# Mix steps of a two-layer hybrid decoder kernel in another order, and the compression copies shared by two engines

### What is the reference?

```python
for l in range(DEPTH):                                   # DEPTH = 2
    h = rms_norm(x, norm_mix[l]) * (1.0 + sc1) + sh1
    x = x + g1 * token_mixing(h, ...)
    h = rms_norm(x, norm_ffn[l]) * (1.0 + sc2) + sh2
    f = swiglu(h, ...) if l % 2 == 0 else moe_ffn(h, ...)
    x = x + g2 * f

def token_mixing(h, w_in, ...):
    ... = jnp.split(h @ w_in, points, axis=-1)           # one projection feeds all mixers
    # native sparse attention: compressed, selected and window scores of 8 heads
    kc = _compress(k_cmp, ...); vc = _compress(v_cmp, ...)   # silu(blocks @ w1) @ w2
    p = _masked_softmax(s, mask); o = p @ v              # times sigmoid(gate_logits)
    # retention: (q k^T * decay) v, normalised per head, times silu(g)
    # forgetting attention: causal softmax with a bias from the forget gates
    cum = jnp.cumsum(jax.nn.log_sigmoid(f_logit), axis=1)
    s = q @ k.T * scale + (cum_q - cum_k)
    merged = gates[0] * (o_nsa @ w_read_nsa) + gates[1] * (o_ret @ w_read_ret) \
           + gates[2] * (o_fox @ w_read_fox)
    return merged @ w_out
```

### What was edited?

- `SLOTS`: `f0` moves seven steps later; the second half of the forget gates is parted into `fl` (log sigmoid) and `f1` (running sums), also later. The turns of call 7 (`a1`, `a1b`) and the outputs of call 6 (`b1`, `b2`) trade places. `o:1` moves two steps later.
- Softmax scaling: before, the first part (t = 0) was scaled in the step of `e1` and the second in that of `b1` (or at the start of that of `b2`, for the calls in `LATE`). After, each is scaled in the step of its own exponentials.
- `k0`: the turned keys and values of the compression lay in one bank, and ScalarE made all eight copies to `kk`. Now they lie in two banks; ScalarE copies the keys and VectorE the values. Two memsets of VectorE go ahead of that.
- After the mix steps, the gate row is made after the last turns of `merged` and not before them, and read after them by VectorE.

```diff
--- before.py
+++ after.py
@@ -189,15 +189,15 @@
 SLOTS = """
 > w1 | > w1 | > w1 | > w1 | > w0 | d > w0 | > w0 | s > w0 | k0 > w2 | kw > w2 | kl > w2 | > w2 |
 > k1 | sg > k1 | > k1 | > k1 | > k1 | > k1 | > k1 | > k1 | > w8 | k2 > w8 | k3 d > w8 | a1:0 > w8 |
-s a2:0 > w3 | f0 a1:1 > w3 | e0:0 a2:1 > w3 | f1 a3:1 b1:0 e0:1 > w3 |
+s a2:0 > w3 | a1:1 > w3 | e0:0 a2:1 > w3 | a3:1 b1:0 e0:1 > w3 |
 b2:0 a1:2 d e1:1 > w4 | a2:2 b1:1 s > w4 | a3:2 b2:1 e0:2 > w4 | b3:1 d e1:2 > w4 |
-a1:3 > w5 | a2:3 b1:2 s > w5 | b2:2 e0:3 d > w5 | b3:2 a1:4 s > w5 |
+a1:3 f0 > w5 | a2:3 b1:2 s > w5 | b2:2 fl e0:3 d > w5 | b3:2 a1:4 f1 s > w5 |
 a2:4 b1:3 > w6 | a3:4 b2:3 e0:4 > w6 | a1:5 b1:4 e1:4 d > w6 | a2:5 b2:4 > w6 |
 a3:5 b3:4 e0:5 s > w7 | b1:5 e1:5 d > w7 | a1:6 > w7 | b2:5 > w7 |
 b3:5 a1b:6 rs > g1.0 | s a2:6 > g1.0 | a3:6 d > g1.0 | s o:0 > g1.0 |
-a1:7 > g0.0 | b1:6 > g0.0 | a1b:7 > g0.0 | b2:6 > g0.0 |
-a2:7 > g0.1 | a3:7 e0:7 > g0.1 | a1:8 e1:7 > g0.1 | b1:7 o:1 > g0.1 |
-a1b:8 > r0.0 | b2:7 > r0.0 | a2:8 > r0.1 | b3:7 a3:8 e0:8 > r0.1 |
+b1:6 > g0.0 | a1:7 > g0.0 | b2:6 > g0.0 | a1b:7 > g0.0 |
+a2:7 > g0.1 | a3:7 e0:7 > g0.1 | a1:8 e1:7 > g0.1 | b1:7 > g0.1 |
+a1b:8 > r0.0 | b2:7 > r0.0 | a2:8 o:1 > r0.1 | b3:7 a3:8 e0:8 > r0.1 |
 e1:8 > r1.0 | b1:8 > r1.0 | b2:8 > g1.1 | b3:8 > g1.1 | > g1.1 | > g1.1 | > g2.0 | o:2 > g2.0 | > g2.0 | > g2.0 |
 > r1.1 | > r1.1 | > r2.0 | > r2.0 | > g2.1 | > g2.1 | > g2.1 | > g2.1 | m > r2.1 | > r2.1
 """
@@ -323,7 +323,7 @@
 
 
 
-T_USES = {"k0": 1, "k2": 1, "o": 2, "s": 1}
+T_USES = {"k0": 2, "k2": 1, "o": 2, "s": 1}
 O_USES = {"k3": 1, "f1": 1, "d": 1}
 
 
@@ -343,7 +343,6 @@
 
 S_COUNT = {"cmp": 1, "sel": 2, "win": 2, "ret": 1, "fox": 2}
 P_COUNT = {"cmp": 1, "sel": 2, "win": 2, "ret": 0, "fox": 2}
-LATE = [c for subs, *_ in SLOTS for sub, c in subs if sub == "b1" and ("e1", c) in subs]
 S_SIGNALS = sum(S_COUNT[k] for k, _ in CALLS)
 P_SIGNALS = sum(P_COUNT[k] for k, _ in CALLS)
 
@@ -1012,7 +1011,8 @@
 
                 if sub == "k0":
                     pe.wait_ge(roped, 3 * l + 1)
-                    turned([proj[:, t, c0:c0 + 2 * HD] for c0 in (C_NKC, C_NVC) for t in range(TT)], P)
+                    for c0 in (C_NKC, C_NVC):
+                        turned([proj[:, t, c0:c0 + 2 * HD] for t in range(TT)], P)
                 elif sub == "k2":
                     pe.wait_ge(hid_ready, 2 * l + 2)
                     turned([hid[0:30, kv, k * P:(k + 1) * P] for kv in range(2) for k in range(2)], 32)
@@ -1149,9 +1149,9 @@
                 n_h[0] += 4
                 lhs, dsts = of_h(n_h[0] - 3), [take_A(), take_A()]
                 product(dsts, lhs, 1, last=False)
-                gate_row(l, 2)
                 pe.wait_ge(merged_ready, 2 * l + 2)
                 turn8(lambda t, k: merged[t][:, k * P:(k + 1) * P], 2, 4)
+                gate_row(l, 2)
                 product(dsts, lambda j, t: lhs(j + CK, t), 1, first=False)
                 last_output()
                 gap = 10 if l == 0 else 2 * ADA - 2
@@ -1615,12 +1615,12 @@
             def compression(sub, l):
                 if sub == "k0":
                     pt, free = T_in()
-                    for i in range(4):
-                        kv, g = divmod(i, 2)
-                        src = pt[g * HD:(g + 1) * HD, kv * SEQ:(kv + 1) * SEQ]
-                        copy(kk[0:HD, i, :], src)
-                        ins = copy(kk[HD:P, i, 0:SEQ - 1], src[:, 1:SEQ])
+                    for g in range(2):
+                        src = pt[g * HD:(g + 1) * HD, 0:SEQ]
+                        copy(kk[0:HD, g, :], src)
+                        ins = copy(kk[HD:P, g, 0:SEQ - 1], src[:, 1:SEQ])
                     ins.then_inc(free, 1)
+                    skip(b.T, 1)
                 elif sub == "kl":
                     act.wait_ge(win_ready, l + 1)
                     copy(win_hi[:, :, 0:480], win[:, :, :, :, :].rearrange("p v j g n -> p v (j g n)")).then_inc(win_hi_ready, 1)
@@ -2100,12 +2100,18 @@
 
             def compression(sub, l):
                 if sub == "k0":
-                    b.T.take()
-                elif sub == "kw":
-                    v = b.T.n - 1
-                    dve.wait_ge(T_free[b.T.slot(v)], b.T.before(v) + 1)
                     V.memset(win_hi[:, :, 480:578].bitcast(F32), 0.0)
                     V.memset(win_lo[:, :, 480:578].bitcast(F32), 0.0)
+                    skip(b.T, 1)
+                    pt, free = T_in()
+                    for g in range(2):
+                        at = pt[g * HD:(g + 1) * HD, 0:SEQ]
+                        V.tensor_copy(kk[0:HD, 2 + g, :], at)
+                        ins = V.tensor_copy(kk[HD:P, 2 + g, 0:SEQ - 1], at[:, 1:SEQ])
+                    ins.then_inc(free, 1)
+                elif sub == "kw":
+                    for v in range(b.T.n - 2, b.T.n):
+                        dve.wait_ge(T_free[b.T.slot(v)], b.T.before(v) + 1)
                     for kv in range(2):
                         for g in range(2):
                             for jh in range(2):
@@ -2133,8 +2139,10 @@
                     link(V.tensor_scalar(fox[:, 1, :], fox[:, 0, :], -1.0, None, ALU.mult))
                     V.tensor_tensor(fox[:, 1, :], fox[:, 1, :], fox[:, 0, :], ALU.min).then_inc(z_ready, 1)
                     return
-                dve.wait_ge(e_ready, l + 1)
-                V.scalar_tensor_tensor(fox[:, 3, :], fox[:, 0, :], 0.0, fox[:, 2, :], ALU.min, ALU.subtract).then_inc(ls_ready, 1)
+                if sub == "fl":
+                    dve.wait_ge(e_ready, l + 1)
+                    V.scalar_tensor_tensor(fox[:, 3, :], fox[:, 0, :], 0.0, fox[:, 2, :], ALU.min, ALU.subtract).then_inc(ls_ready, 1)
+                    return
                 po, free = O_in()
                 cs = po[:, 0:16].rearrange("p (t h) -> p t h", t=TT)
                 V.tensor_scalar(cum[:, :, :, 0], cs, 1.0 / SCALE, None, ALU.mult)
@@ -2272,12 +2280,9 @@
                 last = None
                 for subs, kind, which, i in MIXES[l]:
                     for sub, c in subs:
-                        if sub == "b2" and c in LATE:
-                            scaled(1, c, l)
-                    for sub, c in subs:
                         if sub in ("k0", "kw", "kl", "k2", "k3"):
                             compression(sub, l)
-                        elif sub in ("f0", "f1"):
+                        elif sub in ("f0", "fl", "f1"):
                             forget_gates(sub, l)
                         elif sub in ("a2", "a3"):
                             scores(sub, c, l)
@@ -2306,10 +2311,8 @@
                             ada_columns(n_pair)
                             n_pair += 1
                     for sub, c in subs:
-                        if sub == "e0" and CALLS[c][0] == "cmp" or sub == "e1":
-                            scaled(0, c, l)
-                        elif sub == "b1" and CALLS[c][0] in ("sel", "win", "fox") and ("e1", c) not in subs:
-                            scaled(1, c, l)
+                        if sub in ("e0", "e1"):
+                            scaled(int(sub[1]), c, l)
                     if last:
                         ended(*last, l)
                         if last == ("r", (2, 0), 1):
@@ -2327,8 +2330,8 @@
                         pa, free = A_in()
                         V.tensor_copy(gw[:, half * W:(half + 1) * W], pa[:, :]).then_inc(free, 1)
                         dve.wait_ge(free, b.A.before(b.A.n - 1) + 1)
+                lo_merged(2, 4)
                 gate_rows()
-                lo_merged(2, 4)
                 for half in range(2):
                     v = use(2, AHEAD * (1 - half))
                     for t in range(TT):
```

### Where does the old version spend its time?

One profiled execution on the slowest core, in us unless ns is written; L12 is line 12 of the kernel. 1 busy time (PEld: TensorE's weight loads), 2 busy tenths in 40 slices (PEclk: granted clock), 3 DMA queues, 4 the chain that ended last, 5 costly groups with the idle time before them and its releaser, 6 DMA issues.

```text
span 1958.3 us, 29535 instructions
## 1 busy us (share of the span) xinstructions
PE 1880.5 (96%) x10802; PEld 1438.2 (73%) x10802; DVE 1478.7 (76%) x1531; ACT 1143.9 (58%) x1245; POOL 95.6 (5%) x134
## 2 busy tenths in 40 slices
PE   5999999999999999999999999999999999999996
PEld 3877778789987777787676676766767767667774
DVE  3766576745567665757888889888888898988888
ACT  2554554334435555542667767677677676767773
POOL 0620100000005201000000000000000000000000
PEclk9999999999999999999999999999999999999998
DMA  8846435585557544353999999999999999999993
GB/s 312 304 166 221 170 128 175 204 314 194 189 179 241 211 152 151 125 176 133 340 347 360 350 348 353 350 350 355 341 357 356 337 351 347 360 358 335 358 361 133
DMA packets 275637, 533.09 MB, mean 272 GB/s; under 512 B 10768, under 2 KB 23392, under 8 KB 275424
## 3 DMA queue, kind: packets, MB, share of 16 engines
q1 hardware_dynamic: 275552, 531.91, 76.5%
HBM read 530.83 MB, written 1.05 MB: 272 GB/s over the span
## 4 chain that ended last, share of the span: by engine, by line
PE 83%; DVE 9%; ACT 3%; DMA 2%; DVEq 2%; issue 1%; SPq 1%; ACTq 0%
PE pA L748 17%; PE pA L749 16%; PE pA L750 16%; PE pA L753 8%; PE pO L748 5%; PE pO L749 5%; PE pO L750 5%; PE pO L753 5%; PE pT L806 3%; DVE w_lo L1877 2%; DVE wide_lo L1922 1%; DMA tab<-in_tables 1%; DVEq L2526 1%; ACT w_hi L1455 1%; ACT wide_hi L1455 1%
## 5 line engine op out<-in xcount | busy, mean ns | idle before, releaser
L1922 DVE TENSOR_TENSOR wide_lo<-raw,wide_hi 128x2048 fp32r<-128x2048 f32 x336 | 761.7, 2291 | 120.6 <-ACT wide_hi L1455 101.2
L1455 ACT ACTIVATE wide_hi<-raw 128x2048 fp32r<-128x2048 f32 x336 | 644.5, 1921 | 211.6 <-PE pO L750 118.0
L1455 ACT ACTIVATE w_hi<-raw 128x1024 fp32r<-128x1024 f32 (+1 forms) x242 | 251.5, 1046 | 327.7 <-PE pA L750 223.6
L1877 DVE TENSOR_TENSOR w_lo<-raw,w_hi 128x1024 fp32r<-128x1024 f32 (+1 forms) x242 | 295.5, 1236 | 158.5 <-ACT w_hi L1455 151.0
L748 PE MATMUL pA<-wide_hi,x_lo 128*96 128x512 f32 x896 | 356.3, 398 | 1.7 <-DVE wide_lo L1922 1.0
L749 PE MATMUL pA<-wide_lo,x_hi 128*96 128x512 f32 x896 | 353.7, 395 | 0.0
L750 PE MATMUL pA<-wide_hi,x_hi 128*96 128x512 f32 x896 | 351.1, 392 | 0.0
L748 PE MATMUL pA<-w_hi,h_lo 128*128 128x512 f32 (+2 forms) x560 | 226.7, 405 | 14.9 <-DVE w_lo L1877 10.9
L749 PE MATMUL pA<-w_lo,h_hi 128*128 128x512 f32 (+2 forms) x560 | 217.2, 388 | 0.0
L750 PE MATMUL pA<-w_hi,h_hi 128*128 128x512 f32 (+2 forms) x560 | 217.1, 388 | 0.0
L748 PEld LDWEIGHTS pA<-wide_hi,x_lo 128*96 128x96 f32 x896 | 144.6, 161 | 65.3 <-issue 3.5
(11 more groups left out here) (275 smaller groups left out, 2237.8 us busy)
## 6 DMA issues: line engine op xcount, KB each, us to landing
raw<-in_moe_w SPq DMA_DIRECT2D x336, 1024.0 KB, 6.7
raw<-in_w_in SPq DMA_DIRECT2D x56, 1024.0 KB, 6.3
raw<-in_ada_w SPq DMA_DIRECT2D x48, 1024.0 KB, 6.4
raw<-in_ffn_w SPq DMA_DIRECT2D x33, 1024.0 KB, 5.0
raw<-in_w_out SPq DMA_DIRECT2D x8, 1024.0 KB, 5.0
raw<-in_cmp_k_w SPq DMA_DIRECT2D x4, 1024.0 KB, 7.8
raw<-in_cmp_v_w SPq DMA_DIRECT2D x4, 1024.0 KB, 11.1
raw<-in_w_read_nsa SPq DMA_DIRECT2D x4, 1024.0 KB, 6.0
```

Source lines behind the costliest of these rows:

```text
L1455: return nc.scalar.activation(dst, src, ACT.Copy)
L1877: V.tensor_tensor(w_lo[m][:, 0:n], raw[s][:, i * n:(i + 1) * n], w_hi[m][:, 0:n].bitcast(F32), ALU.subtract).then_inc(raw_done, 1)
L1922: V.tensor_tensor(wide_lo[m][:, :], raw[g][:, :], wide_hi[m][:, :].bitcast(F32), ALU.subtract).then_inc(raw_done, 2)
```

### How fast was the old version?

| | before |
|---|---|
| median of 3 runs | 1961.74 us (1961.16 to 1961.96) |
| the profiled execution, time | 1960.09 us |
| its span | 1958.3 us |
| PE (TensorE matmul) busy | 1880.5 us, 96% |
| PEld (weight load) busy | 1438.2 us, 73% |
| DVE (VectorE) busy | 1478.7 us, 76% |
| ACT (ScalarE) busy | 1143.9 us, 58% |
| chain that ended last | PE 83%, DVE 9%, ACT 3% |
| DMA | 533.09 MB, mean 272 GB/s |
| mean granted clock of TensorE | 0.986 of full speed |

### What was expected?

TensorE was taken to set the pace in both layers' mix stages. Terms of 3.3 + 1.4 + 1.1 + 0.5 = 6.3 us a layer, 13.5 with the gates, a third given back, left 8.5 us: 1953 us, between 1945 and 1961.

### Faster or slower?

The kernel now needs 1.1% less time.

| | before | after |
|---|---|---|
| median | 1961.96 us (1961.16 to 1965.83, 5 runs) | 1941.26 us (1940.55 to 1942.66, 5 runs) |
| ratio to before | | 0.9891 (95% interval 0.9877 to 0.9905) |
| the profiled execution, time | 1960.09 us | 1941.37 us |
| its span | 1958.3 us | 1939.6 us |

A forecast was written before the change was run, and what follows sets the result against it.

The forecast's parts named there:

- Scaling the softmax in the step of its own exponentials: Mix stage, both layers: scaling comes one step ahead of TensorE's turn, taking all 3.3 us of waits for S off.
- The later forgetting gates: Mix stage, second layer only: moving the forgetting gates later may take 0.9 us off, once.
- The turns of a forgetting call and the outputs of retention traded: Mix stage, each layer: the traded turns may take TensorE's 1.1 us wait behind L2180, half counted, 0.5 us.
- The gate row behind the turns of merged: Mix stage, each layer: gate rows behind the turns fill TensorE's 1.2 us wait for h_lo; 1.1 us in the sum.
- The compression copies shared by ScalarE and VectorE: Compression, each layer: window sums start about 1.4 us sooner, taking most of 1.1 and 0.5 us of waits off.
- A third of 13.5 us given back: Whole gain: freed time in a dense chain partly returns as other waits, leaving 8.5 us.
- The loss that was feared: Each layer: VectorE stands about 2 us in four or five steps, w_lo splits run late; 1967 us, slower 0.11.

### Why was the prediction right or wrong?

The direction was right and the place too, but the time was forecast at 1953 us (1945 to 1961) and came out at 1941.26 us. The forecast gain was 8.5 us; it was 20.7.

The main cause of the result: in the mix stages TensorE sets the pace and had to stand for small parts of the attention that reached it a little late, and the new order brings each of them in time. The mix stages became 22.7 us shorter by this: some 14 us less idle time of TensorE, and some 8.5 us less busy time for the same matmuls, which goes with time at half clock (1.2 GHz in place of 2.4) that lay behind its waits and is gone there. Outside the mix 3.9 us were lost. From the first calls after the compression to the product with w_out TensorE stood 8.0 us in the first layer and 8.9 us in the second before, and 0.0 and 0.1 us after. Putting one part of the new order back at a time raised the time from 1941.26 us to 1946.15 us (forgetting gates early), 1946.46 us (scaling late), 1945.92 us (turns of forgetting and outputs of retention as before) and 1942.59 us (gate row ahead). No single part is the cause; three of them weigh about the same.

Step by step:

- **Scaling the softmax in the step of its own exponentials, forecast 3.3 us a layer: right.** Putting the late scaling back cost 5.2 us of time, 3.9 and 3.7 us in the stretches, and TensorE's waits for S, the scaled probabilities, returned with 3.3 and 3.2 us. In the kernel before, the longest of them came from VectorE doing copies and a split before a scaling whose exponentials had been ready for almost 4 us.
- **The later forgetting gates, forecast 0.9 us, once: the step that failed most.** Putting them back cost 4.9 us, and the stretch that held them shrank from 40.8 to 35.5 us in the first layer and from 40.5 to 35.5 us in the second (0.6 us of each is work that only moved to the next stretch). The forecast saw only TensorE's wait for the log sigmoid in VectorE's order. The dear part was on ScalarE: the exponential and the logarithm need a table load of 1.28 us each, and both stood between a rounding of weights and the copy to kT, the turned keys, that TensorE waited for. The list of waits had a row for kT, 1.5 us in each layer, and it was left out of the sum. With the logarithm alone taken away (made a second exponential in the kernel before, and so with other values of the gates), that wait fell to 0.2 us and the kernel took 1957.81 us in place of 1961.92. The Trainium skill, page "ScalarE: Activation LUTs", section "What ACT_TABLE_LOAD costs", gives about 1283 ns for a load, and the trace agrees with 1.28 us. It adds a drain that makes it about 2.66 us for each switch; here two loads and two short activations took 3.0 us in all (107.36 to 110.40 us), so in this place the measured time decides.
- **The turns of a forgetting call and the outputs of retention traded, forecast half of a 1.1 us wait a layer: too small.** Putting them back brought that wait and a 1.0 us wait for the turned probabilities PT back, 2.4 us a layer and 4.7 us of time. The PT wait was in the list as well and was not counted.
- **The gate row behind the turns of merged, forecast 1.1 us a layer: right in kind, 0.8 us a layer measured.** It hides the wait for h_lo; 1.3 us of time.
- **The compression copies shared by ScalarE and VectorE, forecast to start the window sums 1.4 us sooner and to take most of 1.6 us of waits off each layer: wrong in sign.** They cost 1.9 us a layer, 31.4 us where the stretch took 29.5. With the copies back on ScalarE the kernel took 1934.34 us, 6.9 us less. ScalarE took 3.1 us for the eight copies. The forecast did not ask what VectorE had to do meanwhile: its own copies and a split, so that four more copies of 0.43 us pushed the window sums from 4.1 to 4.9 us behind TensorE's turn. That is 0.8 of the 1.9 us; another 0.8 us are waits for w_lo, where two splits took 3.55 us in place of 2.56, for a reason that no run shows. VectorE is what sets this stretch: in the second layer its length was 31.4 us both in the kernel after, with no time at 1.2 GHz and 3.3 us of idle TensorE, and with the early gates put back, where TensorE had 3.4 us at 1.2 GHz and 2.0 us of idle.
- **A third of 13.5 us given back, 5 us: wrong.** The mix stages gained 22.7 us in the profiled runs. The loss that was feared did begin: in the first layer VectorE stood 14.4 and 4.7 us for exponentials inside a step (2.0 and 1.8 us before), as the two rows below show. But the splits run up to three halves ahead, and TensorE's wait for w_lo was 0.2 us from 100 to 350 us and 0.6 us in the same part of the second layer.
- **What the forecast had no term for: the clock.** In the mix stages the kernel before had four stretches with a granted clock of 0.5, which is 1.2 GHz, 17.1 us together. Each began close to the end of a wait of TensorE: at 111.5 us, 0.8 us after one of 1.5 us for kT; at 664.5 us, 1.3 us after one of 0.9 us for the log sigmoid; at 739.5 us, as one of 2.1 us for S ended; at 790.8 us, 1.6 us after one of 1.1 us for a bank. All these waits are gone in the kernel after, and so is the half clock behind them. It had one such stretch in the mix, 3.4 us from 83.1 us on, just behind a wait of 2.0 us in the compression, and there it cost nothing: the compression took 31.4 us in both layers, with and without it. In a stretch that TensorE sets, 3.4 us at 1.2 GHz cost 1.6 us (40.8 us in the kernel before, with 6.8 us of it, against 39.2 us for the same steps with the early gates put back, with 3.4 us). By this the 17.1 us are worth about 8 us of the 22.7, an estimate from these two times, and the busy time that was saved, 8.5 us, agrees. Half clock was not removed from the run, though: 54.8 and 54.2 us in all. In the kernel after, 10 us more of it lie in the start, which took 2.0 us longer.

VectorE's waits in the kernel after, 100 to 350 us, us in total, times, longest:

```profile
DVE stat L2219 <- ACT S L1598: 14.4, 7, 3.4
...
DVE stat L2213 <- ACT S L1592: 4.7, 1, 4.7
```

What stays open: one at a time, the parts put back differ from the kernel after by 4.9, 5.2, 4.7, 1.3 and -6.9 us, 9.2 us in sum, and not 20.7. In the mix stages of the profiled runs the sum is 16.0 us (5.8, 7.6, 4.8, 1.6 and -3.8) of 22.7. The 6.7 us between these two are about what the stretches at 1.2 GHz cost that the kernel before had and these kernels did not (about 8 us less the 1.6 us that came back with the early gates). The waits together seem to bring half clock that they mostly do not bring one part at a time. What is left between 16.0 and 9.2 us lies outside the mix, where the time at 1.2 GHz differs from kernel to kernel, and why it does is open. All this was read from the traces of one execution each and not tested by itself; no run put several parts back together.

### What carries over to other kernels?

Where one engine sets the pace, go through its whole list of waits and price every row, also those that the change seems not to name; ask for each what stood in front of the releaser on its own engine, above all table loads and splits. Share work between engines only after looking at what the receiving engine does in that very place: an engine that is free on average was the one that set this stretch. A consumer that works ahead by several buffers can take stalls of a few microseconds inside a step, and such a stall is cheap if it brings the next input of the pacing engine forward. When a group of matmuls takes longer than its twin, look at the granted clock of that very stretch before looking for a wait.

### What did the runs show of the hardware?

- A table load costs what waits behind it: the same number of loads is in both kernels (three a layer for the gates and the exponentials), yet moving the gates away from the copy to kT gave 4.9 us, and making the logarithm an exponential, which leaves one load of the three in that place, took 4.1 us off the kernel before.
- Nearly the same total at 1.2 GHz (54.8 and 54.2 us, mean granted clock 0.986 in both) went with different costs: 3.4 us of it cost 1.6 us in the first calls, which TensorE sets, and nothing in the compression, which VectorE sets. Of the total, 15 to 17 us lie in the last 30 us of every profiled run.
- The stretch of the dense SwiGLU is the same work in all eight profiled kernels, and its length went with its time at 1.2 GHz: 247.9 us with 3.4 us of it (one run), 249.4 to 249.8 us with 6.8 us (four runs), 252.0 to 252.2 us with 13.7 us (three runs). The start went the same way: 67.5 to 68.5 us with 10.2 us of it (five runs), 68.9 and 69.0 us with 13.7 us, 69.5 us with 20.5 us. Which of the two brings the other about no run shows.
- A wait of the same length was not always followed by half clock: with the early gates put back, 1.5 us of waiting for kT came in both layers, and only the first layer's stretch had 3.4 us at 1.2 GHz (granted clock 0.96 and 1.00).
